# A two-block kernel: low parts ahead of the statistics, both masks at the end of a score, square roots by ScalarE and VectorE per tile, rotary scores of tile 1 from stacked parts

### What does this kernel compute?

```python
def _layer_norm(x, g, b):
    mu = jnp.mean(xf, axis=-1, keepdims=True)
    var = jnp.mean(jnp.square(xf - mu), axis=-1, keepdims=True)
    y = (xf - mu) * lax.rsqrt(var + LN_EPS) * g + b
...
def _mla_mixer(...):                      # 8 heads, 128 + 64 columns for each
    q_nope, q_pe = q[..., :QK_NOPE], _rope(q[..., QK_NOPE:], cos, sin)
    k_pe = _rope(ckv_full[..., None, KV_LORA:], cos, sin)[:, :, 0, :]
    def block(args):                      # 2 blocks of 128 queries
        s = (einsum("bqhd,bkhd->bhqk", qn, k_nope) + einsum("bqhd,bkd->bhqk", qp, k_pe)) * scale
        allowed = k_chunk[None, :] <= q_chunk[:, None]        # chunks of 64
        p = jax.nn.softmax(jnp.where(allowed[None, None], s, -jnp.inf), axis=-1)
        return jnp.einsum("bhqk,bkhd->bqhd", p, v)
...
def rms_norm(x, w):
    return x * lax.rsqrt(jnp.mean(x * x, axis=-1, keepdims=True) + EPS) * w
...
    x = x + 0.5 * swiglu(rms_norm(x, ffn2_norm[i]), ...)      # the last stage
return rms_norm(x, final_norm)
```

### What does the change do?

- Scores of the latent attention: the two masks of a head come together after both tiles' products, in place of one behind each tile's. For heads 2 to 7, tile 1's rotary term is formed by two fp32r matmuls in place of one float32 matmul: the 64 rotary rows of a head take half of the 128 rows, so high and low parts of the queries are stacked on the rows against the high keys, which stand in both halves, and a second matmul takes the rest of the keys in the head's own half and zeros in the other. ScalarE makes six more parts (two of 64 x 512, four of 64 x 256) and VectorE four, between head 1's exponentials and the copy of the values.
- The norms after the latent attention's input and output (2 and 3): VectorE makes tile 0's low part before tile 1's statistics, in place of behind them. Norm 2's tile 1 is turned in the middle of the first low-part products, in place of behind them.
- The RMS norms 4 and 7: the root is a Sqrt on ScalarE and a reciprocal on VectorE, tile by tile, in place of an add and a power on GpSimd. A Sqrt of one element a row stands ahead of each of the two groups.
- At the end, tile 1's second half is scaled in one VectorE operation out of the accumulator; its first half goes to ScalarE.
- The gated rows y of the hybrid mixer are scaled, turned and split tile by tile, in place of half by half.

```diff
@@ -318,6 +320,14 @@
+        def rope_queries(h):
+            return hh[:, h // 2, h % 2 * P:(h % 2 + 1) * P]
+        rope_high = ((slice(0, ROPE), 0), (slice(ROPE, P), 1))
+        late_queries = slice(P, TOKENS)
+        rope_keys, rope_key_rest = hl[:, 0, :], (hl[:, 1, :], hl[:, 2, :])
@@ -484,10 +494,10 @@
                 tile, c = n // 2, slice(n % 2 * HALF, (n % 2 + 1) * HALF)
-                if n < 3:
-                    sp.wait_ge(norm[7]["tok"], n + 1)
+                if n == 2:
+                    sp.wait_ge(norm[7]["resid"], 2)
                 else:
-                    sp.wait_ge(norm[7]["resid"], 3)
+                    sp.wait_ge(norm[7]["tok"], min(n, 2) + 1)
@@ -566,9 +576,7 @@
-            for tile in range(TILES):
-                layer_norm_root(4, [tile])
-                rms_root(4, tiles=[tile])
+            layer_norm_root(4)
@@ -680,6 +687,21 @@
+            def first_part(b, tile, eps):
+                act.wait_ge(norm[b]["squares"], 2 * tile + 1)
+                then(copy(rms_part[:, tile:tile + 1], mean_sq[:, tile, 0:1], bias=eps))
+            def deviation(b, tile):
+                act.wait_ge(norm[b]["squares"], 2 * tile + 2)
+                nc.scalar.activation(rms_dev[:, tile:tile + 1], mean_sq[:, tile, 1:2], ACT.Sqrt,
+                                     bias=rms_part[:, tile:tile + 1]).then_inc(rms_taken, 1)
+            def prepare_sqrt():
+                nc.scalar.activation(rms_part[:, 2:3], half_neg[:, :], ACT.Sqrt, scale=-1.0)
@@ -971,6 +993,15 @@
+            def rope_parts_hi():
+                for half, i in rope_high:
+                    copy(hh[half, :, i * P:(i + 1) * P], q_rot[half, :, late_queries]).then_inc(mla["t_hi"], 1)
+                for half, i in rope_high:
+                    copy(rope_keys[half], k_rot[half, i, :]).then_inc(mla["t_hi"], 1)
+                for half, i in rope_high:
+                    copy(rope_key_rest[1 - i][half], k_rot[half, 1 - i, :]).then_inc(mla["t_hi"], 1)
@@ -978,14 +1009,15 @@
                     exps_a(h)
+                if h == 1:
+                    rope_parts_hi()
...
                     act.wait_ge(slab_used, UV + 1)
-                    copy(v_a[:, 0, :].rearrange("p (h n) -> p h n", h=2), acc[:, 0:2, :]).then_inc(mla["v0"], 1)
+                    copy(v_a[:, 0, :].rearrange("p (h n) -> p h n", h=2), acc[:, 0:2, :]).then_inc(mla["values"], 1)
                 if 2 <= h <= 5:
-                    act.wait_ge(mla["v0"], 1)
-                    act.wait_ge(mla["v1"], 1)
+                    act.wait_ge(mla["values"], TILES)
@@ -997,11 +1029,18 @@
             mlp_part(1, 3)
+            prepare_sqrt()
             round_slab(S_SG[0] + 1)
-            mean_squares(4, (0, 1))
+            mean_squares(4, [0])
+            first_part(4, 0, RMS_EPS)
+            mean_squares(4, [1])
+            deviation(4, 0)
...
             round_slab(S_SG[0] + 2)
-            mean_squares(4, (2, 3))
+            mean_squares(4, [2])
+            first_part(4, 1, RMS_EPS)
+            mean_squares(4, [3])
+            deviation(4, 1)
@@ -1125,7 +1164,7 @@
                 act.wait_ge(hy["y_ps_t"], g + 1)
-                copy(xh[:, 4 * (g // 2):4 * (g // 2) + 4, (g % 2) * P:(g % 2 + 1) * P],
+                copy(xh[:, 4 * (g % 2):4 * (g % 2) + 4, (g // 2) * P:(g // 2 + 1) * P],
@@ -1137,10 +1176,15 @@
             glu_part(1, 6)
-            acc_squares(7, S_SG[1] + N_SG - 1, range(4))
-            act.wait_ge(norm[7]["resid"], 2)
+            prepare_sqrt()
+            for tile in range(TILES):
+                acc_squares(7, S_SG[1] + N_SG - 1, [2 * tile])
+                first_part(7, tile, 4.0 * RMS_EPS)
+                acc_squares(7, S_SG[1] + N_SG - 1, [2 * tile + 1])
+                deviation(7, tile)
+            act.wait_ge(norm[7]["resid"], 1)
             act.wait_ge(norm[7]["rstd"], 2)
-            copy(x_tok[:, 1, HALF:D], x_tok[:, 1, HALF:D], scale=rstd[:, 3:4]).then_inc(norm[7]["resid"], 1)
+            copy(x_tok[:, 1, 0:HALF], x_tok[:, 1, 0:HALF], scale=rstd[:, 3:4]).then_inc(norm[7]["resid"], 1)
@@ -1237,6 +1281,11 @@
+            def rms_root(b, tile):
+                dve.wait_ge(rms_taken, (TILES if b == 7 else 0) + tile + 1)
+                vec.reciprocal(rstd[:, 2 + tile:3 + tile], rms_dev[:, tile:tile + 1]).then_inc(norm[b]["rstd"], 1)
@@ -1416,7 +1465,11 @@
             mlp_part(0)
-            layer_norm(2, S_MLA - 1, 32, "tok", lambda: split_slab(S_MLA + 1), behind_sum=lambda: operand_lo(2, [0]))
+            def slab_and_low_rows(m, b):
+                split_slab(m)
+                operand_lo(b, [0])
+            layer_norm(2, S_MLA - 1, 32, "tok", lambda: slab_and_low_rows(S_MLA + 1, 2))
@@ -1506,6 +1559,16 @@
+            def rope_parts_lo():
+                for (half, i), (other, _) in zip(rope_high, rope_high[::-1]):
+                    dve.wait_ge(mla["t_hi"], 4 + i)
+                    rest(hh[other, :, i * P:(i + 1) * P], q_rot[half, :, late_queries], hh[half, :, i * P:(i + 1) * P])\
+                        .then_inc(mla["t_lo"], 1)
+                for half, i in rope_high:
+                    dve.wait_ge(mla["t_hi"], 6 + i)
+                    rest(rope_key_rest[i][half], k_rot[half, i, :], rope_keys[half]).then_inc(mla["t_lo"], 1)
@@ -1516,18 +1579,24 @@
                 if h == 1:
+                    rope_parts_lo()
                     dve.wait_ge(slab_used, UV + 1)
-                    vec.tensor_copy(halves(v_a[:, 1, :]), acc[:, 2:4, :]).then_inc(mla["v1"], 1)
+                    vec.tensor_copy(halves(v_a[:, 1, :]), acc[:, 2:4, :]).then_inc(mla["values"], 1)
...
                     split_slab(WO + RING)
-            layer_norm(3, WO + 3, 32, "tok", lambda: split_slab(WO + 1 + RING), behind_sum=lambda: operand_lo(3, [0]))
+            layer_norm(3, WO + 3, 32, "tok", lambda: slab_and_low_rows(WO + 1 + RING, 3))
...
             mlp_part(1)
-            layer_norm(4, S_SG[0] - 1, 48, "resid", lambda: split_slab(S_SG[0] + 1),
-                       lambda: rms_norm(4, gain2[:, :], (2, 4), 48, [0]), roots=(1, 3))
+            def second_slab_and_rows():
+                split_slab(S_SG[0] + 1)
+                rms_root(4, 0)
+                rms_norm(4, gain2[:, :], (2, 4), 48, [0])
+            layer_norm(4, S_SG[0] - 1, 48, "resid", second_slab_and_rows, roots=(1, 3))
             operand_lo(4, [0])
+            rms_root(4, 1)
@@ -1687,23 +1756,22 @@
                     output_b(HEADS - 1)
-            for c in HALVES:
-                for tile in range(TILES):
-                    y = y_tok[:, tile, :]
-                    dve.wait_ge(hy["rstd"], tile + 1)
+            for tile in range(TILES):
+                y = y_tok[:, tile, :]
+                dve.wait_ge(hy["rstd"], tile + 1)
+                for c in HALVES:
...
             def y_rest(g):
-                tile, f = g % 2, g // 2
+                tile, f = g // 2, g % 2
...
-            y_rest(0)
-            y_rest(1)
+            for g in range(3):
+                y_rest(g)
             split_slab(HZ + 3 + RING)
-            y_rest(2)
@@ -1716,13 +1784,13 @@
             glu_part(1)
+            rms_root(7, 0)
             rms_norm(7, gain[:, :], (1, 2), 16, [0], of_acc=True)
-            for h, c in enumerate(HALVES):
-                dve.wait_ge(norm[7]["squares"], 3 + h)
-                vec.tensor_tensor(x_tok[:, 1, c], acc[:, 2 + h, :], gain[:, c], ALU.mult).then_inc(norm[7]["resid"], 1)
+            dve.wait_ge(norm[7]["squares"], 3)
+            vec.tensor_tensor(x_tok[:, 1, HALVES[0]], acc[:, 2, :], gain[:, HALVES[0]], ALU.mult).then_inc(norm[7]["resid"], 1)
+            rms_root(7, 1)
             dve.wait_ge(norm[7]["rstd"], 2)
-            dve.wait_ge(norm[7]["resid"], 1)
-            vec.tensor_scalar(x_tok[:, 1, HALVES[0]], x_tok[:, 1, HALVES[0]], rstd[:, 3:4], None, ALU.mult)\
+            vec.scalar_tensor_tensor(x_tok[:, 1, HALVES[1]], acc[:, 3, :], rstd[:, 3:4], gain[:, HALVES[1]], ALU.mult, ALU.mult)\
@@ -2036,8 +2104,7 @@
-            fresh_product(2, DQ, BY_FOUR, [acc[:, 0, 0:Q_LORA]], Q_LORA, 0)
-            turn_tile(2, x_tok, 1)
+            fresh_product(2, DQ, BY_FOUR, [acc[:, 0, 0:Q_LORA]], Q_LORA, 0, lambda: turn_tile(2, x_tok, 1), 4)
@@ -2098,7 +2165,8 @@
                     score(h, 0, S[:, 0:P])
-                    score(h, 1, S[:, P:384]).then_inc(q["scores"], 1)
+                    ins = score(h, 1, S[:, P:384])
+                    (masks(S) if masks else ins).then_inc(q["scores"], 1)
@@ -2132,10 +2200,19 @@
                 queries, keys = slice(tile * P, (tile + 1) * P), slice(0, (tile + 1) * P)
-                mm(dst, q_nope[:, h, queries], k_nope[:, h, keys], start=True, stop=False, skip_group_check=True)
-                mm(dst, q_rot[:, h // 2, queries], k_rot[:, h % 2, keys], start=False, stop=False, skip_group_check=True)
-                return mm(dst[:, tile * P + P - ATTN_CHUNK:tile * P + P], mask_row[:, :], mask_ones[:, :], start=False,
```

(34 more changed lines are left out.)

### Where does the old version spend its time?

One profiled execution on the slowest core, in us unless ns is written; L12 is line 12 of the kernel. 1 busy time (PEld: TensorE's weight loads), 2 busy tenths in 40 slices (PEclk: granted clock), 3 DMA queues, 4 the chain that ended last, 5 costly groups with the idle time before them and its releaser, 6 DMA issues.

```text
span 1082.4 us, 14950 instructions
## 1 busy us (share of the span) xinstructions
PE 1070.4 (99%) x5909; PEld 929.2 (86%) x5909; DVE 701.0 (65%) x781; ACT 543.2 (50%) x633; POOL 52.5 (5%) x99
## 2 busy tenths in 40 slices
PE   8999999999999999999999999999999999999998
PEld 7888888888898888888878888889998888888886
DVE  4778756566775775656686565555888767555563
ACT  5553644444466364444355444445756746444442
POOL 1001000000200100000020000002040100000000
PEclk9999999999999999999999999999999999999999
DMA  9954765555571486555557556544685347655631
GB/s 310 294 203 150 251 191 183 194 188 155 138 255 63 162 276 186 186 189 186 188 161 235 193 189 194 194 135 146 202 249 187 118 157 235 201 178 188 195 109 39
DMA packets 138975, 201.68 MB, mean 186 GB/s; under 512 B 9144, under 2 KB 112800, under 8 KB 138928
## 3 DMA queue, kind: packets, MB, share of 16 engines
q1 hardware_dynamic: 136000, 191.25, 55.2%
q0 software_dynamic: 2928, 9.79, 2.8%
HBM read 199.95 MB, written 1.06 MB: 186 GB/s over the span
## 4 chain that ended last, share of the span: by engine, by line
PE 95%; DVE 2%; ACT 1%; DMA 1%; issue 0%; POOL 0%; SPq 0%; POOLq 0%; DVEq 0%; ACTq 0%
PE up L1795 26%; PE up L1798 14%; PE acc L1806 12%; PE acc L1807 12%; PE acc L1809 12%; PE up L1746 2%; PE up L1747 2%; PE up L1748 2%; PE acc L1934 2%; PE acc L1925 2%; PE acc L1926 1%; PE up L1868 1%; DMA raw<-in_sc_w_in 1%; PE acc L2267 1%; PE up L1772 1%; PE up L1776 1%
## 5 line engine op out<-in xcount | busy, mean ns | idle before, releaser
L1161 DVE TENSOR_TENSOR weight_lo<-raw,weight_hi 128x2048 fp32r<-128x2048 f32 (+4 forms) x184 | 411.4, 2240 | 109.2 <-ACT weight_hi L635 109.2
L635 ACT ACTIVATE weight_hi<-raw 128x2048 fp32r<-128x2048 f32 (+4 forms) x184 | 343.7, 1871 | 154.5 <-PE acc L1809 147.5
L1795 PE MATMUL up<-x_parts,weight_hi 128*128 128x512 f32 x1232 | 307.5, 391 | 0.0
L1795 PEld LDWEIGHTS up<-x_parts,weight_hi 128*128 128x128 f32 x1232 | 224.5, 188 | 42.2
L1798 PEld LDWEIGHTS up<-x_parts,weight_lo 128*128 128x128 f32 x1232 | 168.1, 190 | 12.0
L1806 PE MATMUL acc<-weight_hi,hh 128*128 128x512 f32 x448 | 175.3, 391 | 0.0
L1807 PE MATMUL acc<-weight_lo,hh 128*128 128x512 f32 x448 | 175.0, 391 | 0.0
L1798 PE MATMUL up<-x_parts,weight_lo 128*128 128x256 f32 x1232 | 171.8, 282 | 0.0
L1809 PE MATMUL acc<-weight_hi,hl 128*128 128x512 f32 x448 | 138.5, 390 | 0.0
L635 ACT ACTIVATE tmp_a<-up 128x512 f32<-128x512 f32 x52 | 31.1, 598 | 148.2 <-PE up L1798 148.2
L1809 PEld LDWEIGHTS acc<-weight_hi,hl 128*128 128x128 f32 x448 | 84.1, 188 | 17.9
(11 more groups left out here) (265 smaller groups left out, 1094.8 us busy)
## 6 DMA issues: line engine op xcount, KB each, us to landing
raw<-in_ff_w SPq DMA_DIRECT2D x64, 1024.0 KB, 5.5
raw<-in_ffn_w_down SPq DMA_DIRECT2D x22, 1024.0 KB, 5.0
raw<-in_ffn_w_gate SPq DMA_DIRECT2D x20, 1024.0 KB, 5.3
raw<-in_ffn_w_up SPq DMA_DIRECT2D x20, 1024.0 KB, 5.3
raw<-in_w_in SPq DMA_DIRECT2D x14, 1024.0 KB, 5.7
raw<-in_sc_w_in SPq DMA_DIRECT2D x11, 1024.0 KB, 7.7
raw<-in_w_out SPq DMA_DIRECT2D x6, 1024.0 KB, 6.2
raw<-in_sc_w_out SPq DMA_DIRECT2D x4, 1024.0 KB, 5.1
```

What stands on the lines that cost most here:

```text
L635: return nc.scalar.activation(dst, src, ACT.Copy, **kw)
L1161: return vec.tensor_tensor(dst, whole, high.bitcast(F32), ALU.subtract)
L1795: mm(bank.rearrange("p (a n) -> p a n", a=2), w_h[k], x_parts[:, k, :, :], start=k == 0, stop=k == KD - 1, skip_group_check=True)
```

### How fast was the old version?

| what | before |
|---|---|
| median of 3 runs | 1082.63 us |
| lowest, highest | 1082.36, 1082.77 us |
| profiled execution, its own time | 1084.25 us |
| profiled execution, span | 1082.4 us |
| granted TensorE clock, share of full | 0.998 |
| PE busy (5,909 matmuls) | 1070.4 us, 99% |
| DVE busy | 701.0 us, 65% |
| ACT busy | 543.2 us, 50% |
| POOL busy | 52.5 us, 5% |
| chain that ended last | PE 95%, DVE 2%, ACT 1%, DMA 1% |

### What happened to the run time?

New time over old: 0.9973, so close to no change.

The kernel became slightly faster: 1079.74 us (median of 8 runs, 1078.98 to 1080.56) against 1082.72 us (8 runs, 1082.36 to 1084.14). The ratio is 0.9973, with a 95% interval of 0.9963 to 0.9982, so about 3.0 us, somewhere between 1.9 and 4.0.

The account below looks back on a forecast made before the run. TensorE, busy for 1070.4 of 1082.4 us, was taken to bound the kernel. Savings of 1.2 (scores), 0.9 (norm 3), 0.5 (norm 2), 0.4 (norm 4) and 0.5 (end) sum to 3.5 us, giving 1079.1 us, between 1077.4 and 1081.0.

Parts of the forecast that it names:

- Scores: Latent attention scores: fp32r rotary matmuls and grouped masks, less what is given back and a hold, counted as 1.2 us.
- Two fp32r matmuls: Tile 1's rotary term: 0.24 us in place of 0.43, saving 0.19 a head, 1.15 us over six heads.
- The masks together: Latent scores: grouping removes a 0.09 us mask-to-float32 change eight times, 0.7 us; float32 to fp32r may ask as much back.
- the hold: Latent attention: VectorE's longer row of work ahead of the value copy holds head 2's probabilities back about 0.3 us.
- Norm 3: Tile 0's low part leaves tile 1's chain; TensorE's 0.7 us x_tok wait and a second short one go: 0.9 us.
- norm 2: A gap showing as 0.32 us of issue behind the turning, filled with low products, gives about 0.5 us.
- Norm 4: Of the 1.0 us of TensorE waits for normed, 0.4 us goes with the shorter root.
- End: Last chain: a one-column Sqrt and reciprocal take half of the 0.57 us power and its add, saving 0.5 us.
- The gated rows y: Hybrid mixer's y rows: the new order gives nothing, since TensorE shows no wait there.
- The way to the other side: Norm 4's and last chain: ScalarE table changes around each Square and Sqrt cost some 4 us, ending at 1083.5; slower 0.04.

### Why was the prediction right, and which of its terms were off?

The main cause of the measured 3 us is that TensorE, which is busy for 99% of the span, needs 1.1 us less for the latent attention, mostly by cheaper matmuls, and 2.3 us less at four places (norms 2, 3 and 4 and the y rows), where short waits went; none of it was given back later. These figures, and those of single stages below, come from one profile of each kernel, as differences between the start times of equally numbered matmuls. Read so, putting the order at norms 2 and 3 back alone cost 1.55 us, putting the scores back alone 1.11, putting the roots back alone 1.08 at norm 4 and 0.41 at the end, and putting the y rows back 0.32, while from matmul 300 on all other stages stayed within 0.05 us. By the medians of 10 runs each the first two cost 1.1 and 0.4 us, with intervals that allow the stages' figures.

The forecast of 1079.1 us with a sum of 3.5 us met 1079.74 us and a drop of 3.0 (1.9 to 4.0). The stages sum to 3.5 as well, but not by the same terms: that the total came so near is in part luck, as the misses at the end and at the y rows offset each other, and so do two inside the scores.

- **Scores, 1.2 us forecast, 1.10 measured, by two misses that offset each other.** Two fp32r matmuls were said to take 0.24 us in place of 0.43, and they do: tile 1's two terms took 0.87 us with float32 alone and 0.67 with the parts. The masks together were said to save 0.09 us a head, with as much perhaps given back where float32 is followed by fp32r. A head went from 1.45 to 1.36 us with the masks together and to 1.19 with the parts, so nothing was given back for the fp32r. With the masks together and no parts the attention was 0.52 us shorter than before; the parts brought 0.58 more. That is 1.7 us of shorter matmuls, of which 1.1 arrived: the hold, said to be 0.3 us and ahead of head 2's probabilities, by VectorE, came to some 0.6 and stands mostly ahead of head 0's, the first to be turned. There TensorE lost 0.52 us, first to ScalarE's six parts (0.36 us of it shows as a wait). With these parts made earlier 0.30 us of the 0.52 came back at that place, but only 0.18 by the end of the attention, as the wait for VectorE's normalization of head 1, 0.20 us before the change, grew to 0.33. The 1.2 us was no exact sum either: the forecast's own terms give 1.55 us with nothing given back and 1.0 with all of it.
- **Norm 3, 0.9 forecast, 0.94 measured; norm 2, 0.5 forecast, 0.60 measured.** Right in mechanism and size. With the old order VectorE waits 0.67 and 0.66 us for the product ahead of norm 3's two statistics of tile 1, and tile 0's low part (1.28 us) fits into that. At norm 2 the earlier turning was changed as well, and the two edits were not tried apart.
- **Norm 4, 0.4 forecast for the shorter root, 0.50 measured: right, though why the root was late had not been seen.** Of the two waits for normed (the scaled rows), the larger, 0.75 us, was tile 0's, and it came from an operation of one column on GpSimd that took 1.71 us where the median of the same eight operations is 0.22. It can be seen in these rows of the kernel before (timeline):

```profile
547.21 2.29 DVE L1161 TENSOR_TENSOR weight_lo<-raw,weight_hi 128x2048 fp32r<-128x2048 f32 x1 [0.22 <-ACT weight_hi L635]
547.88 1.71 POOL L564 TENSOR_SCALAR rstd<-mean_sq 128x1 f32<-128x1 f32 x1 [2.89 <-ACT normed L690]
...
551.35 1.32 PE L1868 MATMUL up<-cst,normed 128*128 128x128 f32 x8 [0.75 <-DVE normed L1250]
```

  GpSimd's add starts during VectorE's subtraction of two SBUF tensors and ends at 549.59, 0.09 us after it. The Trainium skill, "SBUF — State Buffer", section "SBUF: two separate sides", says that such a VectorE operation and a GpSimd operation that reads SBUF exclude each other for a whole instruction; both traces with the root on GpSimd agree. With the scaling of tile 0's rows left where it was, between tile 1's two statistics, the new root alone gave 0.51 us (62.21 to 61.70). The new place of the scaling adds nothing to that (61.71), but with the root on GpSimd it cost 0.58 us (62.79 against 62.21), as both statistics of tile 1 then stand behind the late root.
- **End, 0.5 forecast, 0.12 measured: the term that was mis-sized.** The shorter root was to bring the 0.5 us, and it brings 0.41: that is what the stretch behind the last matmul grew by when the root was put back. But the same part of the change reads tile 1's second half out of the accumulator in one operation of 0.75 us, where before the closing operation took 0.49, and with GpSimd's root this form alone costs 0.29 us (6.03 against 5.74). The forecast counted the short root and left out the new closing operation. The old form was not tried with the short root. The end before and after (timeline):

```profile
1078.21 0.57 POOL L567 TENSOR_TENSOR rstd<-rstd,half_neg 128x1 f32<-128x1 f32 x1
1078.81 0.49 DVE L1725 TENSOR_SCALAR x_tok<-x_tok,rstd 128x512 f32<-128x512 f32 x1 [0.30 <-POOL rstd L567]
1078.87 0.72 ACT L635 ACTIVATE x_tok<-x_tok,rstd 128x512 f32<-128x512 f32 x1 [1.08 <-POOL rstd L567]
1079.33 0.81 SPq L491 DMA_DIRECT2D out<-x_tok  x2
```

```profile
1072.75 0.29 ACT L699 ACTIVATE rms_dev<-mean_sq,rms_part 128x1 f32<-128x1 f32 x1
1073.08 0.16 DVE L1288 RECIPROCAL rstd<-rms_dev 128x1 f32<-128x1 f32 x1 [1.05 <-ACT rms_dev L699]
1073.28 0.75 DVE L1793 SCALAR_TENSOR_TENSOR x_tok<-acc,rstd,gain 128x512 f32<-128x512 f32 x1
1073.34 0.72 ACT L642 ACTIVATE x_tok<-x_tok,rstd 128x512 f32<-128x512 f32 x1 [0.29 <-DVE rstd L1288]
1074.08 0.81 SPq L501 DMA_DIRECT2D out<-x_tok  x2
```

  Before, VectorE's half was ready 0.3 us ahead of ScalarE's, and its transfer was issued meanwhile. Now both end within 0.03 us of each other. SyncE issues the second transfer 0.38 us after the first in both kernels, so a later first half delays both.
- **The gated rows y, nothing forecast, 0.30 measured: missed.** The forecast said that TensorE shows no wait there. Its matmuls don't, but its weight loads do. In the kernel before (timeline):

```profile
865.75 0.42 PEld L2340 LDWEIGHTS up<-cst,normed 128*128 128x128 f32 x4 [0.37 <-DVE normed L1694]
```

  The turning waited 0.37 us for tile 1's rows, and these for tile 1's root, because the first half of tile 1 came second; two waits of 0.24 us followed. With tile 0's halves first there are two such waits, of 0.25 and 0.24 us, and the stage went from 39.86 to 39.56 us.
- **The way to the other side, that ScalarE changes its function table around each Sqrt, did not come.** A load stands ahead of each of the two groups alone (eight loads in the kernel, where there were six), where ScalarE waits for the product anyway. Its price was loose as well: 4 us on top of the forecast 1079.1 would give 1083.1 us, where the forecast said 1083.5. In the kernel after (timeline):

```profile
534.45 1.28 ACT L704 ACT_TABLE_LOAD   x1
...
540.88 1.92 ACT L642 ACTIVATE weight_hi<-raw 128x2048 fp32r<-128x2048 f32 x1 [4.93 <-PE acc L1877]
```

  The Trainium skill, "ScalarE: Activation LUTs", section "What ACT_TABLE_LOAD costs", gives about 1283 ns for the load itself, and the trace agrees with 1.28 us.

What stays open is the 0.5 us between the stage sum (3.5) and the medians (3.0). The interval holds both, and the first 300 matmuls alone differ by more than that from one profile to the next; which of the two is nearer was not settled.

### What carries over to other kernels?

Where TensorE is busy for 99%, look for its short waits at the seams between stages in both of its rows, matmuls and weight loads, and move work of VectorE that fills idle time ahead of a statistic out of the chain behind it. A tiny operation on GpSimd beside a long VectorE operation with two SBUF inputs can take as long as what is left of the latter: 1.71 us in place of 0.22. When a change at the end shortens one operation and lengthens the next, cost both. And when two profiles are compared, take the start off first, by equally numbered matmuls.

### What did the runs show of the hardware that had not been expected?

A matmul behind the narrow bf16 mask (64 columns) takes some 0.09 us longer, from its start to the next, than in a row of its own kind: a float32 term of 256 columns 0.52 us in place of 0.43 to 0.44, and an fp32r product of 512 columns 0.32 in place of 0.23, as in these rows of the kernel after:

```profile
322.95 0.22 PE L2213 MATMUL up<-mask_ones,mask_row 128*128 128x64 bf16 x2
323.01 0.48 PE L1874 MATMUL acc<-weight_hi,x_parts 128*128 128x512 f32 x1
323.33 0.39 PE L1875 MATMUL acc<-weight_lo,x_parts 128*128 128x512 f32 x1
323.56 0.39 PE L1874 MATMUL acc<-weight_hi,x_parts 128*128 128x512 f32 x1
```

Whether the change of type costs it, as the forecast read it, or the narrow matmul ahead was not tried; two masks in a row cost it once. A step from float32 to fp32r in a head's scores costs nothing that shows: the two terms together took 0.67 us, 0.43 and twice 0.12.

The granted clock fell to the lower level (0.51 of full) for some 3 us at the start of the profiled execution of the kernel before, after TensorE had waited 2.2 us; in the profile with the stacked parts made earlier it waited 2.3 us at the same place and kept the full clock. The 1.7 us by which the starts differ are in large part this, and nothing of the change stands there.
